# Another order of loads and rows in the opening of a two-block transformer kernel

**Trace summary.** How to read it: one execution, slowest core, us unless ns; L and a number is a source line. 1 busy time by engine, 2 the same in 40 slices (tenths; PEclk the granted TensorE clock), 3 DMA queues, 4 the chain that set the end, 5 groups by cost and what they waited for, 6 DMA issues and landing times. The chain is left out here.

```text
span 2936.9 us, 37821 instructions
## 1 busy us (share of the span) xinstructions
PE 2806.8 (96%) x14123; PEld 2266.0 (77%) x14123; DVE 1854.0 (63%) x2960; ACT 1285.6 (44%) x2032; POOL 573.2 (20%) x378
## 2 busy tenths in 40 slices
PE   7999998999999999899999999999999998999999
PEld 4766675788887777677988788888878767888886
DVE  6465787778788578836555222444431347999997
ACT  4355634642223242434444312222211236999995
POOL 1000020000001555211000222212122112534443
PEclk9999998999999999999999999999999998999999
DMA  6000063565445747433101212110322225778774
GB/s 253 30 23 16 9 250 151 198 214 178 144 159 193 277 177 263 147 116 110 36 24 58 79 72 102 37 50 29 107 72 76 93 113 208 259 269 273 255 262 170
DMA packets 116407, 407.32 MB, mean 139 GB/s; under 512 B 23556, under 2 KB 29988, under 8 KB 104736
## 3 DMA queue, kind: packets, MB, share of 16 engines
q1 hardware_dynamic: 82104, 348.82, 32.6%
q10 hardware_dynamic: 16440, 39.98, 3.7%
q0 software_dynamic: 17712, 16.52, 2.6%
HBM read 402.05 MB, written 82.66 MB: 165 GB/s over the span
## 5 line engine op out<-in xcount | busy, mean ns | idle before, releaser
L646 PE MATMUL psum<-ff_g,ffo_w_split 128*128 128x512 f32 x1056 | 252.2, 398 | 18.3 <-POOL ffo_w_split L566 12.2
L566 POOL TENSOR_TENSOR ffo_w_split<-ffo_w_raw,ffo_w_split 128x352 fp32r<-128x352 f32 x120 | 137.1, 1171 | 605.7 <-ACT ffo_w_split L511 605.7
L646 PEld LDWEIGHTS psum<-ff_g,ffo_w_split 128*128 128x128 f32 x1056 | 199.7, 191 | 65.9 <-POOL ffo_w_split L566 16.2
L4216 DVE TENSOR_TENSOR ex_g_lo<-ex_g_raw,ex_g_hi 128x1024 fp32r<-128x1024 f32 x188 | 220.9, 1216 | 1.4 <-ACT ex_g_hi L4153 1.3
L1027 PE MATMUL psum<-fi_t_sum_hi,fi_w_sum 128*128 128x512 f32 x704 | 220.3, 389 | 0.0
L4153 ACT CAST ex_g_hi<-ex_g_raw 128x1024 fp32r<-128x1024 f32 x188 | 192.0, 1054 | 2.1 <-PE psum L4096 2.1
L1027 PEld LDWEIGHTS psum<-fi_t_sum_hi,fi_w_sum 128*128 128x128 f32 x704 | 132.1, 188 | 27.6
L4094 PE MATMUL psum<-ex_g_hi,ex_x_hi 128*128 128x512 f32 x376 | 151.0, 402 | 0.0
L4096 PE MATMUL psum<-ex_g_hi,ex_x_lo 128*128 128x512 f32 x376 | 147.2, 392 | 0.0
L4095 PE MATMUL psum<-ex_g_lo,ex_x_hi 128*128 128x512 f32 x376 | 147.2, 392 | 0.0
L1027 PE MATMUL psum<-fi_t_sum_lo,fi_w_sum 128*128 128x512 f32 x352 | 136.9, 389 | 0.0
(11 more groups left out here) (659 smaller groups left out, 7565.6 us busy)
## 6 DMA issues: line engine op xcount, KB each, us to landing
ex_g_raw<-in_w_experts_gu_dram SPq DMA_DIRECT2D x32, 2048.0 KB, 8.5
ex_d_raw<-in_w_experts_d_dram SPq DMA_DIRECT2D x32, 1024.0 KB, 9.5
fi_raw<-in_ffn_in_dram SPq DMA_DIRECT2D x22, 1024.0 KB, 5.4
ffo_w_raw<-in_ffn_out_dram SPq DMA_DIRECT2D x31, 704.0 KB, 5.9
wom_w<-in_mod_w_dram SPq DMA_DIRECT2D x8, 2048.0 KB, 8.1
fi_first_raw<-in_ffn_in_dram SPq DMA_DIRECT2D x22, 512.0 KB, 4.2
ff_g<-fi_g SPq DMA_DIRECT2D x43, 256.0 KB, 2.0
ml_raw<-in_w_ml_dram SPq DMA_DIRECT2D x16, 512.0 KB, 5.6
```

The source lines that it names most:

```text
L566: last = nc.gpsimd.tensor_tensor(w_lo[:, v % 2, cols], w_raw[:, v % 2, cols], w_hi[:, v % 2, cols].bitcast(F32), ALU.subtract)
L646: mm = nc.tensor.matmul(chip.psum[:, 2 * u + h, :], w[:, v % 2, k * P:(k + 1) * P], (a[u] if isinstance(a, tuple) else a)[:, c * n_kc + k, ...
L4216: nc.vector.tensor_tensor(cols(g_lo, n), cols(raw.g_raw[i % 3], n), cols(g_hi, n).bitcast(F32), ALU.subtract).then_inc(q["g_lo_made"], 1)
```

**Timings so far.**

| | before |
| --- | --- |
| median of 3 runs | 2942.25 us (2936.54 to 2942.95) |
| profiled execution, its own time | 2938.69 us |
| span of the profile | 2936.9 us |
| granted TensorE clock over the span | 0.982 of full speed |
| busy share PE / DVE / ACT / POOL | 96% / 63% / 44% / 20% |
| the opening up to the first value matmul | 0 to 54.71 us |
| first projection copied out of PSUM | 91.36 us |

**Reference program.**

```python
c_act = jax.nn.silu(c)
mod = (c_act @ ada_w[i] + ada_b[i])[:, None, :]
sh1, sc1, g1, sh2, sc2, g2 = jnp.split(mod, 6, axis=-1)
h = rmsnorm(x, mix_norm_pre[i]) * (1.0 + sc1) + sh1      # x / sqrt(mean(x^2) + eps) * gain * (1 + sc1) + sh1
...
qkv = h @ w_qkv                                          # the opening makes v; q and k come in the stage after it
```

**Patch.** The scale weights are loaded right behind `x`, and the shift weights, the small loads and the value weights behind them. VectorE sums 4 of the shift rows and TensorE takes 4, with the turn of the scale row between its two pairs. VectorE multiplies each row of `x` once by coefficient and reciprocal root (`scaled`); ACT adds the shift while it rounds to `h_hi`, and VectorE adds it again while it subtracts. The tiles `full` go. The value weights are split in two parts (`v_part`), and the splits of the first two projection weights go from GpSimd (POOL) to VectorE and in between the rows on ACT.

```diff
-    SUMMED = 6
+    SUMMED = 4
...
@@ sync
-            sp.dma_start(v_raw[:], A["band_wv"]).then_inc(q["wv_in"], 16)
...
-            load_sh(0)
-            load_sh(1)
-            sp.dma_start(chip.mod_bias[:], A["mod_b"]).then_inc(q["small_in"], 16)
-            sp.dma_start(chip.gains[:], A["gains"].rearrange("p (g k) -> p g k", k=KD)).then_inc(q["small_in"], 16)
+            for u in range(4):
+                sp.dma_start(w_sc[:, 2 * u:2 * u + 2, :].rearrange("p k n -> p (k n)"), A["mod_w"][1, :, 2 * u * D:(2 * u + 2) * D])\
+                    .then_inc(sc_in[u], 16)
             sp.dma_start(rel[:], A["rel"]).then_inc(q["tables_in"], 16)
             sp.dma_start(onehot[:], A["onehot"]).then_inc(q["tables_in"], 16)
             sp.dma_start(mask[:], A["outside"]).then_inc(q["tables_in"], 16)
             for u in range(4):
-                sp.dma_start(w_sc[:, 2 * u:2 * u + 2, :].rearrange("p k n -> p (k n)"), A["mod_w"][1, :, 2 * u * D:(2 * u + 2) * D])\
-                    .then_inc(sc_in[u], 16)
-            load_sh(2)
-            load_sh(3)
+                sp.dma_start(w_sh[:, 2 * u:2 * u + 2, :].rearrange("p k n -> p (k n)"), A["mod_w"][0, :, 2 * u * D:(2 * u + 2) * D])\
+                    .then_inc(sh_in[u], 16)
+            sp.dma_start(chip.mod_bias[:], A["mod_b"]).then_inc(q["small_in"], 16)
+            sp.dma_start(chip.gains[:], A["gains"].rearrange("p (g k) -> p g k", k=KD)).then_inc(q["small_in"], 16)
+            sp.dma_start(v_raw[:], A["band_wv"]).then_inc(q["wv_in"], 16)
+            for m in range(2):
+                weights.load(sp, m)
             sp.wait_ge(q["tabled"], 1)
             sp.dma_start(bias_table_dram, table[:]).then_inc(q["stored"], 16)
-            for m in range(2):
-                weights.load(sp, m)
@@ gpsimd
-            for m in range(2):
-                weights.split_lo(pool, nc.gpsimd, m)
@@ tensor
-            pe.wait_ge(sh_in[SUMMED // 2], 16)
             for k in range(SUMMED, KD):
+                if k % 2 == 0:
+                    pe.wait_ge(sh_in[k // 2], 16)
+                if k == SUMMED + 2:
+                    pe.wait_ge(q["sc_row"], 1)
+                    for m in range(KD):
+                        mm = nc.tensor.matmul(chip.psum[:, 5, SC + m:SC + m + 1], sc_row[0:1, m * P:(m + 1) * P], chip.ones[0:1, 0:1],
+                                              start=True, stop=True)
+                    mm.then_inc(q["sc_turned"], 1)
...
-            pe.wait_ge(q["sc_row"], 1)
-            for m in range(KD):
-                mm = nc.tensor.matmul(chip.psum[:, 5, SC + m:SC + m + 1], sc_row[0:1, m * P:(m + 1) * P], chip.ones[0:1, 0:1],
-                                      start=True, stop=True)
-            mm.then_inc(q["sc_turned"], 1)
...
-            pe.wait_ge(q["v_lo"], 1)
...
+                pe.wait_ge(q["v_lo"], 1 + k // (KD // 2))
@@ scalar
-            act.wait_ge(q["wv_in"], 16)
-            nc.scalar.copy(v_hi[:], v_raw[:]).then_inc(q["v_hi"], 1)
...
+            act.wait_ge(q["wv_in"], 16)
+            nc.scalar.copy(v_part(v_hi, 0), v_part(v_raw, 0)).then_inc(q["v_hi"], 1)
             act.wait_ge(q["sh_rows"], 1)
             nc.scalar.copy(sh_row[:], chip.psum[0:1, 0:2, :].rearrange("p h t -> p (h t)")).then_inc(q["sh_row"], 1)
-            act.wait_ge(q["coef"], 1)
+            nc.scalar.copy(v_part(v_hi, 1), v_part(v_raw, 1)).then_inc(q["v_hi"], 1)
+            act.wait_ge(q["mod"], 2)
             for k in range(KD):
-                if k % 2 == 0:
-                    act.wait_ge(q["t"], k + 1)
-                    if k >= 2:
-                        act.wait_ge(q["lo"], k - 1)
-                    nc.scalar.activation(full[k % 2][:], x[:, k, :], ACT.Identity, scale=coef[:, k:k + 1],
-                                         bias=chip.mod[:, SH + k:SH + k + 1]).then_inc(q["full_a"], 1)
-                full_made(act, k)
-                nc.scalar.copy(h_hi[:, k, :], full[k % 2][:]).then_inc(q["hi"], 1)
-            for m in range(2):
-                weights.split_hi(act, m)
+                act.wait_ge(q["t"], k + 1)
+                nc.scalar.activation(h_hi[:, k, :], x[:, k, :], ACT.Identity, bias=chip.mod[:, SH + k:SH + k + 1]).then_inc(q["hi"], 1)
+                if k in (2, 4):
+                    weights.split_hi(act, k // 2 - 1)
@@ vector
+            def scaled(k):
+                v_.scalar_tensor_tensor(x[:, k, :], x[:, k, :], coef[:, k:k + 1], rstd[:], ALU.mult, ALU.mult).then_inc(q["t"], 1)
...
             dve.wait_ge(q["product"], 1)
             v_.scalar_tensor_tensor(table[:], chip.psum[0:AH, 4, :], 8.0, mask[:], ALU.mult, ALU.add).then_inc(q["tabled"], 1)
+            dve.wait_ge(q["silu"], 1)
+            for k in range(SUMMED):
+                shift_step(k)
             dve.wait_ge(q["root"], 1)
             v_.reciprocal(rstd[:], rstd[:]).then_inc(q["rstd"], 1)
...
+            scaled(0)
+            scaled(1)
             dve.wait_ge(q["sh_turned"], 1)
             v_.tensor_tensor(chip.mod[:, SH:SH + KD], chip.psum[:, 6, SH:SH + KD], chip.mod_bias[:, SH:SH + KD], ALU.add)\
                 .then_inc(q["mod"], 1)
+            remainder(0)
             dve.wait_ge(q["mod"], 2)
...
+            for k in range(KD):
+                dve.wait_ge(q["hi"], k + 1)
+                v_.scalar_tensor_tensor(h_lo[:, k, :], x[:, k, :], chip.mod[:, SH + k:SH + k + 1], h_hi[:, k, :].bitcast(F32),
+                                        ALU.add, ALU.subtract).then_inc(q["lo"], 1)
+                if k + 2 < KD:
+                    scaled(k + 2)
+                if k == 1:
+                    remainder(1)
+            for m in range(2):
+                weights.split_lo(dve, v_, m)
             dve.wait_ge(q["spread"], 16)
             v_.tensor_copy(bias[:], turned[:, :, ::-1]).then_inc(q["bias"], 1)
```

More of the change, by code:

```diff
@@ L1799, in opening @@
     ring = [chip.place(f"op_sq{u}", [P, S], F32, B_AT + (32 + 4 * u) * KIB) for u in range(4)]
-    full = [chip.place(f"op_full{u}", [P, S], F32, FREE_AT + 4 * u * KIB) for u in range(2)]
     rstd = chip.place("op_rstd", [P, S], F32, FREE_AT + 8 * KIB)
@@ L1816, in opening @@
     names = ("made", "zeroed", "cond_in", "small_in", "wv_in", "tables_in", "silu", "square", "paired", "used", "summed", "root",
-             "rstd", "t", "sc_rows", "sc_row", "sh_rows", "sh_row", "sh_summed", "sc_turned", "sh_turned", "mod", "coef", "full_a", "full_d", "hi",
+             "rstd", "t", "sc_rows", "sc_row", "sh_rows", "sh_row", "sh_summed", "sc_turned", "sh_turned", "mod", "coef", "hi",
              "lo", "v_hi", "v_lo", "v_summed", "product", "tabled", "stored", "spread", "bias")
@@ L1823, in half, with v_part @@
         return a[:, n * HALF:(n + 1) * HALF]
-    def full_made(engine, k):
-        engine.wait_ge(q[("full_a", "full_d")[k % 2]], k // 2 + 1)
+    def v_part(a, n):
+        return a[:, n * (KD * W // 2):(n + 1) * (KD * W // 2)]
     with nc.Block() as block:
@@ L1834, in _ @@
                     .then_inc(x_in[u], 16)
-            sp.dma_start(v_raw[:], A["band_wv"]).then_inc(q["wv_in"], 16)
-            def load_sh(u):
-                sp.dma_start(w_sh[:, 2 * u:2 * u + 2, :].rearrange("p k n -> p (k n)"), A["mod_w"][0, :, 2 * u * D:(2 * u + 2) * D])\
-                    .then_inc(sh_in[u], 16)
-            load_sh(0)
-            load_sh(1)
-            sp.dma_start(chip.mod_bias[:], A["mod_b"]).then_inc(q["small_in"], 16)
-            sp.dma_start(chip.gains[:], A["gains"].rearrange("p (g k) -> p g k", k=KD)).then_inc(q["small_in"], 16)
+            for u in range(4):
+                sp.dma_start(w_sc[:, 2 * u:2 * u + 2, :].rearrange("p k n -> p (k n)"), A["mod_w"][1, :, 2 * u * D:(2 * u + 2) * D])\
+                    .then_inc(sc_in[u], 16)
             sp.dma_start(rel[:], A["rel"]).then_inc(q["tables_in"], 16)
@@ L1980, in _, with remainder @@
                 v_.tensor_tensor(a[:], a[:], b[:], ALU.add).then_inc(q["paired"], 1)
[L1981 to L1987, removed]
+            def remainder(n):
+                dve.wait_ge(q["v_hi"], n + 1)
+                v_.tensor_tensor(v_part(v_lo, n), v_part(v_raw, n), v_part(v_hi, n).bitcast(F32), ALU.subtract).then_inc(q["v_lo"], 1)
+            def scaled(k):
+                v_.scalar_tensor_tensor(x[:, k, :], x[:, k, :], coef[:, k:k + 1], rstd[:], ALU.mult, ALU.mult).then_inc(q["t"], 1)
             dve.wait_ge(q["product"], 1)
             v_.scalar_tensor_tensor(table[:], chip.psum[0:AH, 4, :], 8.0, mask[:], ALU.mult, ALU.add).then_inc(q["tabled"], 1)
+            dve.wait_ge(q["silu"], 1)
+            for k in range(SUMMED):
+                shift_step(k)
             dve.wait_ge(q["root"], 1)
             v_.reciprocal(rstd[:], rstd[:]).then_inc(q["rstd"], 1)
[L1992 to L1997, removed]
             dve.wait_ge(q["small_in"], 32)
@@ L2001, in _ @@
                 .then_inc(q["mod"], 1)
+            dve.wait_ge(q["mod"], 1)
```

(5 more changed lines are left out.)

**Predicted.** TensorE was taken to bound the opening from about 25 us: later scale product 0.5 to 1.2, two rows 3.6, uncovered copy 1.00, shorter chain minus 1.2, summed to +4 us, giving 2946 us, 8 in 10 between 2940 and 2951.

**Effect.** The edit hardly moved the run time (+0.27%).

| | before | after |
| --- | --- | --- |
| median | 2938.4 us (21 runs) | 2948.33 us (21 runs, 2941.34 to 2954.27) |
| ratio to before | | 1.0027, 95% interval 1.002 to 1.0033 |
| span of the profile | 2936.9 us | 2943.4 us |
| scale product starts | 24.98 us | 27.40 us |
| first value matmul | 54.71 us | 60.20 us |

The kernel became 0.27% slower, some 8 us by the ratio (5.9 to 9.7 us); the two medians lie 9.9 us apart. The two profiled executions are 6.5 us apart, and that much stands already at the first projection (86.79 - 80.17 = 6.62 us). Behind it the lag wanders between about 4.4 and 8.3 us from block to block and is 6.5 us at the end.

A forecast was written before the change was run, and what follows sets the result against it.

The forecast's parts named there:

- The way to a slower kernel that it had named: Opening and value product: tables land later still, DVE's one queue starves the value product some 3 us, 2950 us; chance 0.26.
- TensorE's chain to the shift row: Opening: TensorE bounds it from about 25 us on; the sum is +4 us at the value product.
- The late tables: Start of the scale product: tables land perhaps 2 us later than 22.75 us, so it starts 0.5 to 1.2 us later.
- The two added rows: Shift row on TensorE: two more shift rows add 3.6 us.
- The uncovered copy: Behind the last shift rows: nothing covers ACT's 1.00 us copy of the shift row any more.
- The shorter chain behind the shift: From finished shift to first value matmul: about 1.2 us less, coefficient ready before, one ACT pass of 1.24 us.
- So 4 us stay to the end: From the value product on: the stage is TensorE's own, faster feeding returns nothing, so +4 us remains, 2946 us.
- a chance of 2 us back: Gap before the value product: shorter, so the clock no longer falls, 2940 us; faster by over 0.2% had 0.09.

**Why the prediction was right in its range and wrong in its class.**

The forecast was 2946 us, within 0.2% as the likeliest class, and the time of 2948.33 us lay inside the range of 2940 to 2951. But the ratio is 1.0027, so the change is slower by over 0.2%, which had been given 0.26. The absolute time flatters the forecast: it counted +4 us from a median of 2942.25 us, and over more runs the kernel before stands at 2938.4 us. The predicted difference was about half of the measured one. The way to a slower kernel that it had named, tables that land later still and a value product that starves, came about by half: the tables were later, and nothing starved.

**The main cause of the outcome was named rightly: TensorE's chain to the shift row became longer, and nothing after it gives that back.** The trace shows the first value matmul at 60.20 instead of 54.71 us and the first projection at 86.79 instead of 80.17 us; the span ends 6.5 us later. Two runs show the two halves. With the three small tables loaded ahead of the scale weights again the first value matmul came 8.02 us earlier than in the changed kernel (some 7 us of it by the tables) and the ratio to before fell from 1.0027 to 1.0012. With only two shift rows left to TensorE it came 4.64 us earlier (3.43 us of it by the rows) and the ratio was 1.0013. With both the kernel took 2934.61 us, a ratio of 0.9987 (0.9978 to 0.9997), though all the rest of the change was kept.

**The late tables: the mechanism was right, the size too small.** The forecast's sum had the scale product start 0.5 to 1.2 us later, because the tables now stand behind four scale weights in the one load queue, and TensorE's queue holds the table product ahead of the scale product. It started 2.42 us later. The tables landed 2.84 us later (25.59 instead of 22.75 us), and the table product itself took 1.88 us instead of 1.03, since TensorE's granted clock had fallen to 0.50 of full speed, 1.2 of its 2.4 GHz, at about 25.2 us, near the end of the 4.00 us in which it had waited for them. The forecast priced the wait and took the matmul's own time from a row at the other clock. The scale product then was 0.57 us shorter in its stretch, so 1.85 us remained.

**The clock was priced from one side only.** In the kernel before, the scale product already ran partly at the lower clock after the waits for its own inputs, and 16.77 us was taken for its cost. Where the tables were loaded ahead of the scale weights and TensorE went from the sums of squares through the table product into the scale product with no gap, the clock stood at 1.00 throughout and the same 32 records took 13.89 us. The Trainium skill's page "TensorE: Matmul & The Clock Gate", in Part 1 on the clock gate, says that the engine's default state is the throttled one and that activity releases it; these rows agree, with 0.50 behind the wait and 1.00 without it.

**The two added rows were right:** 3.6 us forecast, 3.53 us in the trace, 3.43 us in the run that took them away.

**The uncovered copy was right:** 1.00 us forecast for the copy of the shift row that nothing covers any more, and TensorE idles 1.09 us for it.

**The shorter chain behind the shift was right:** about 1.2 us forecast, 1.11 us measured (4.97 instead of 6.08 us from the turn of the shift row to the first value matmul). One pass of ACT in place of two, with the coefficient made before, is the part of the new row scheme that shortened the path. The value stage behind it took that saving back, as the next point shows.

**"So 4 us stay to the end" failed by one term.** The forecast took the stage of the value product to cost the same. It was TensorE's own, as forecast, and did not starve, but it took 1.13 us more: the clock fell later, at about 59.4 us instead of 51.4, after TensorE had become idle at 57.17 and 50.55 us. Before, half of the slow stretch lay in the idle gap, where it costs nothing; after, 5.90 us of it lay on the matmuls instead of 3.39. All four kernels with the new row scheme, whose idle gap ahead of the value product is 3.03 us instead of 4.16, show the longer stage: 26.27 to 26.62 us from the first value matmul to the first projection, against 25.46 us. The forecast had seen the shorter gap only as a chance of 2 us back; it cost time instead. 5.49 + 1.13 makes 6.62 us, and the measured ratio, about 7.9 us with an interval of 5.9 to 9.7, holds it.

**What the rest of the change is worth.** With the tables loaded early and only two shift rows on TensorE, the value product began 6.01 us earlier than in the kernel before the change. The scale product started 3.35 us earlier, and its stretch was 2.87 us shorter without the lower clock; nothing but the order of the loads changed ahead of it on TensorE. From the first shift row on, the stretch to the turn of the shift row took 1.32 us more (TensorE waits 1.09 us for the uncovered copy), the shorter tail gave 1.11 us, and the value stage took 1.15 us more. So by these traces the order of the loads carries the gain, and the rest brought nothing on this path. That is read from traces: no run put the order of the loads alone into the kernel before.

Not settled: with the tables early alone, the time came back by 4.4 us by the ratios and 6.0 us by the medians, where the opening gained 8.0. The profile loses the lead in the feed-forward block, and no run tells whether that is the variation of one execution. With two shift rows on TensorE the same early tables gave 6.86 us in the opening and 7.75 us in the median.

**What to carry to other kernels.**

Before moving a large load ahead in a queue, look at what small loads now stand behind it and which engine's instruction, in its fixed order, waits for them: here some 100 KB of tables behind 4 MB of weights cost the opening some 7 us, the larger part by the wait and the rest by the lower clock after it. Moving work from one engine to another is read from who is idle where the result is awaited: before the change VectorE had its sum of six rows ready at 37.85 us, 7 us before TensorE took it, and the change took two rows off VectorE and gave them to TensorE. And a tail shortened by 1.1 us is worth that only if nothing else grows: here the rows ahead of it grew, and the value product behind it took 1.1 us more.

**What the runs showed of the hardware that was not expected.**

A gap's cost can lie outside the gap, and the longest gap is not the dearest. The scale product took 13.89 us with no gap ahead of it and 16.77 us before the change, behind gaps of 1.95 and 1.20 us with one short product between them. Behind a gap of 4.00 us ahead of that short product it took 16.19 us, and behind one of 4.43 us, in the run with six shift rows on VectorE, only 15.46 us: there the clock had fallen by 23.3 us, 1.8 us before the gap ended, and was back at 30.1 us. The slow stretch around the value product was of about the same length in the kernels before and after, 6.7 us (51.4 to 58.1 and 59.4 to 66.1), and its price was set by how much of it fell on matmuls.

VectorE's copy of the bias table, the same instruction in both kernels, took 5.56 us in the kernel before and 3.35 us after:

```profile
L1782 POOL TENSOR_TENSOR ba_w_lo<-ba_raw,ba_w_hi x2: 2677/4097/5517, 66.3 to 69.0; 128x1024 fp32r<-128x1024 f32 x2
66.66 5.56 DVE L2021 COPY bias<-bias_turned 128x6144 f32<-128x6144 f32 x1
```

```profile
78.93 3.35 DVE L2009 COPY bias<-bias_turned 128x6144 f32<-128x6144 f32 x1
```

Before, GpSimd's two splits ran at the same time; the first row gives their shortest, median and longest time in ns and the starts of the first and last. The first split took the 2.68 us, from 66.33 to 69.01 us, so it ended 2.35 us after the copy had started, and the copy took 2.21 us longer than in the kernel after. The Trainium skill's page "SBUF — State Buffer", in its section "SBUF: two separate sides", says that VectorE, in its two-port modes or with two inputs in SBUF, and GpSimd share a pair of ports that whichever starts first holds for a whole instruction, while the other waits. The 2.21 us agree with that; no run here tried the copy with and without the splits, all else kept. The copies were off the path: VectorE then waited 15.70 us for TensorE in the kernel after and 19.15 us in the kernel before.
